# The first stage of a two-block kernel: its conditioning products taken from rounded halves of the weights

## The chip, the cores and the metric

The program runs on one core of a Trainium2 chip. The metric is the device time of one execution in microseconds, the median of the runs shown. On the core, TensorE (PE) multiplies out of SBUF into PSUM, VectorE (DVE) and ScalarE (ACT) do elementwise work, GpSimd (POOL) does nothing in the stage concerned, and SyncE (SP) issues most of the transfers, which 16 DMA engines carry out. Each engine runs its own list of instructions in order and waits on semaphores.

## The reference, cut to what matters

The reference is a transformer-like chain: an attention layer, a recurrent layer, and a second block. The stage that changes prepares the first two layers. It computes the conditioning of both layers and the normalised, modulated input of the first:

```python
def adaln(cond, ada_w, ada_b):
    m = jax.nn.silu(cond) @ ada_w + ada_b
    return jnp.split(m, 3, axis=-1)

def modulate(x, gain, shift, scale):
    return rms_norm(x, gain) * (1 + scale) + shift

def attn_layer(x, ctx, c, c_ctx, norm_g, ada_w, ada_b, w_in, ...):
    shift, scale, gate = adaln(c, ada_w, ada_b)
    shift_c, scale_c, gate_c = adaln(c_ctx, ada_w, ada_b)
    u = modulate(x, norm_g, shift[:, None], scale[:, None]) @ w_in
    ...
```

`cond` is one row of 1024 numbers for the latent tokens and one for the context tokens, so `silu(cond) @ ada_w` is a product of 2 rows with a 1024 by 3072 matrix. It is done twice, for `attn_ada_w` and for `rec_ada_w`. There are 1024 latent tokens and 256 context tokens of width 1024, in float32.

## The kernel before, in words

The program is a row of stages with a barrier between them. The first is `front_stage`; the next, `gemm("g1")`, multiplies the modulated tokens by `attn_w_in`. Nothing of g1 is issued before the front stage has ended.

**Weights.** The two conditioning matrices come in 16 chunks of 128 rows by 3072 columns (1536 KB), 8 for `attn` and then 8 for `rec`, into a ring `w` of four buffers. SP issues chunk c once PE has used chunk c-4 (`w_used`). The ten token tiles `xs[m]` (128 by 1024) are issued between them. For each chunk, PE does six products (L165): the stationary operand is `sc[:, k, :]`, the two silu columns, and 512 columns of the float32 weights move past it into `row[n][0:2]`. These `row` tiles take six of the eight PSUM banks.

**First phase, the `attn` chunks.** While PE works on them, ACT squares and sums the token tiles (L221), DVE makes the inverse roots, and then scales the ten tiles (L283).

**`results(a)`.** When a layer's eight chunks are in, DVE copies each of the six rows to `rb` (L265), two buffers. PE turns the first four into columns by four transposes each (L175) and spreads the last two over 128 partitions with `sel` (L180). DVE then makes `modA`, `modB` (L268 to L271) and adds to the gate (L279). `results(0)` is for `attn`, `results(1)` for `rec`.

**Second phase, the `rec` chunks.** The table `slots` in the code puts token tiles ahead of chunks: no tile ahead of the first, one ahead of the next, two ahead of the one after, and so on in turn. `flip_x(m)` transposes a token tile by eight transposes into `pt[0]` and `pt[1]` (L192), and waits until both halves of the tile before it have left `pt`. ACT modulates the first half (L234) and rounds it (L238), DVE modulates the second half (L290), rounds it (L48) and makes both low parts (L53). `results(1)` waits for the low parts of all ten tiles.

## Time and profile before

| | us |
|---|---|
| median of 3 runs | 5128.11 (5126.58 to 5156.59) |
| the profiled execution, its own time | 5132.08 |
| its span, first to last instruction | 5130.3 |
| PE busy | 4459.7 (87%) |
| first product of the first stage starts | 11.27 |
| last instruction of the first stage on DVE starts | 141.74 |
| first product of g1 starts | 154.52 |

The busy time of an engine is read per stretch: a high share over the whole span says nothing of the first 155 us. PEclk is the granted clock of TensorE as a share of 2.4 GHz, so 0.50 is its level of 1.2 GHz and 1.00 is 2.4 GHz. A matmul on float32 operands leaves two records in the trace. A transpose leaves one, and so does a matmul on operands that were rounded first (written `F32R` in the code); the trace prints both kinds as f32. Two later stages give rows for comparison: the one after g1 (`attn_prep_stage`), in which TensorE is half idle, and the output projections (`project_stage`, line 2629), which multiply rounded operands.

### The profile page before, as it was taken

How to read it: one execution, taken by the hardware profiler on the slowest of the kernel's cores; microseconds unless marked ns; L12 is line 12 of the kernel's file. 1: busy time of each engine (PE TensorE's matmuls, PEld its weight loads, DVE VectorE, ACT ScalarE, POOL GpSimd, SP SyncE). 2: the span in 40 equal slices, each digit the busy share in tenths (PEclk: the TensorE clock that was granted, in tenths of full speed). 3: DMA queues.
4: the chain of work that ended last, by engine and by line, in shares of the span. 5: the costliest groups of instructions: out<-in, count | busy, mean ns of one | idle time of the engine just before them, and what ended most of it. 6: DMA issues, size and time to landing. Idle time of an engine off the chain costs nothing. (4 is left out here: it accounts for less than half of the span.)

```text
span 5130.3 us, 66670 instructions
## 1 busy us (share of the span) xinstructions
PE 4459.7 (87%) x25309; PEld 3742.1 (73%) x25309; DVE 2235.8 (44%) x3938; ACT 1482.0 (29%) x3162; POOL 854.8 (17%) x834
## 2 busy tenths in 40 slices
PE   8899269799779898799999987998698788899998
PEld 2899158799579892499999982444588566788786
DVE  3111457333431215677777755546511545111134
ACT  2111135465431113322222224001411454222133
POOL 0000045110000281343444436000000000000000
PEclk9999579899889997799999997998899899999999
DMA  7222353110422464411111114022223422111121
GB/s 294 81 82 74 115 126 71 34 40 6 153 88 88 139 226 171 142 38 28 44 44 38 43 41 151 25 94 94 91 96 104 126 81 83 58 49 45 41 84 68
DMA packets 290864, 448.20 MB, mean 87 GB/s; under 512 B 76436, under 2 KB 211702, under 8 KB 286049
## 3 DMA queue, kind: packets, MB, share of 16 engines
q1 hardware_dynamic: 290314, 439.62, 26.9%
q10 hardware_dynamic: 288, 5.07, 0.3%
q8 instruction: 166, 2.72, 0.2%
q14 instruction: 96, 0.79, 0.0%
HBM read 320.33 MB, written 129.27 MB: 88 GB/s over the span
## 5 line engine op out<-in xcount | busy, mean ns | idle before, releaser
L379 PE MATMUL g_acc<-g_wh,l_x_high 128*128 128x416 f32 (+2 forms) x1856 | 636.4, 343 | 59.8 <-DVE g_wl L53 59.8
L379 PE MATMUL g_acc<-g_wh,l_x_low 128*128 128x416 f32 (+2 forms) x1856 | 635.1, 342 | 0.0
L379 PE MATMUL g_acc<-g_wl,l_x_high 128*128 128x416 f32 (+2 forms) x1856 | 634.2, 342 | 0.0
L1499 POOL TENSOR_TENSOR scan_X<-scan_GA,scan_masks 64x256 f32<-64x256 f32 x480 | 361.5, 753 | 236.9 <-ACT scan_GA L1427 202.3
L379 PEld LDWEIGHTS g_acc<-g_wh,l_x_high 128*128 128x128 f32 x1856 | 350.8, 189 | 68.2 <-DVE g_wl L53 47.2
L446 DVE COPY g_o<-g_acc 128x416 f32<-128x416 f32 (+2 forms) x116 | 65.5, 565 | 706.7 <-PE g_acc L379 706.7
L379 PEld LDWEIGHTS g_acc<-g_wl,l_x_high 128*128 128x128 f32 x1856 | 351.6, 189 | 4.9
L379 PEld LDWEIGHTS g_acc<-g_wh,l_x_low 128*128 128x128 f32 x1856 | 350.9, 189 | 4.2
L3111 POOL TENSOR_TENSOR g_x<-g_x,g_o 128x512 f32<-128x512 f32 x8 | 11.1, 1395 | 1924.5 <-ACT g_o L3049 1924.4
L433 ACT COPY g_o<-g_acc 128x416 f32<-128x416 f32 (+2 forms) x116 | 56.4, 486 | 867.7 <-PE g_acc L379 867.7
L2895 PE MATMUL ffi_acc<-l4a_x_high,ffi_wh 128*128 128x512 f32 x704 | 274.7, 390 | 12.9 <-DVE ffi_wl L53 12.9
L2895 PE MATMUL ffi_acc<-l4a_x_low,ffi_wh 128*128 128x512 f32 x704 | 274.6, 390 | 0.0
L2895 PE MATMUL ffi_acc<-l4a_x_high,ffi_wl 128*128 128x512 f32 x704 | 274.3, 390 | 0.0
L53 DVE TENSOR_TENSOR ffi_wl<-ffi_w,ffi_wh 128x1024 fp32r<-128x1024 f32 x44 | 53.9, 1225 | 392.2 <-ACT ffi_wh L2905 392.2
L1297 PE MATMUL scan_bank<-scan_T,scan_X 128*128 128x64 f32 x1600 | 206.1, 277 | 19.3 <-DVEq L1608 11.8
L1297 PEld LDWEIGHTS scan_bank<-scan_T,scan_X 128*128 128x128 f32 x1600 | 191.1, 192 | 26.9 <-POOL scan_X L1499 25.4
L1305 PE MATMUL scan_bank<-scan_Pm,scan_TT 128*128 128x64 f32 x1600 | 195.6, 276 | 0.0
L1305 PEld LDWEIGHTS scan_bank<-scan_Pm,scan_TT 128*128 128x128 f32 x1600 | 188.4, 193 | 0.0
L1435 ACT COPY scan_Pm<-scan_bank 128x256 f32<-128x256 f32 x200 | 74.4, 372 | 383.0 <-PE scan_bank L1297 383.0
L1778 POOL TENSOR_TENSOR g_cu<-g_cu,g_ctaps 128x1536 f32<-128x1536 f32 x24 | 86.3, 3598 | 558.1 <-DMA g_cu<-s_U 557.9
L53 DVE TENSOR_TENSOR g_wl<-g_w,g_wh 128x832 fp32r<-128x832 f32 (+2 forms) x104 | 101.5, 1039 | 156.6 <-ACT g_wh L430 156.6
L2895 PEld LDWEIGHTS ffi_acc<-l4a_x_high,ffi_wh 128*128 128x128 f32 x704 | 132.6, 188 | 40.8 <-issue 13.3
(480 smaller groups left out, 9805.7 us busy)
## 6 DMA issues: line engine op xcount, KB each, us to landing
scan_F<-s_FE SPq DMA_DIRECT2D x160, 192.0 KB, 3.7
s_U<-g_o SPq DMA_DIRECT2D x120, 208.0 KB, 2.0
s_FE<-feat_f SPq DMA_DIRECT2D x10, 2304.0 KB, 7.8
ffi_w<-in_w_ffn_in SPq DMA_DIRECT2D x44, 512.0 KB, 3.8
g_cu<-s_U SPq DMA_DIRECT2D x24, 768.0 KB, 5.5
g_w<-in_attn_w_in SPq DMA_DIRECT2D x8, 1664.0 KB, 7.0
pj_o<-s_O SPq DMA_DIRECT2D x26, 512.0 KB, 4.5
front_w<-in_attn_ada_w SPq DMA_DIRECT2D x8, 1536.0 KB, 11.1
```

The costliest lines, as they stand in the source:

```text
L53: return eng.tensor_tensor(to, src, hi.bitcast(F32), ALU.subtract)
L379: mm = pe.matmul(acc[r][:, 0:wn], xT[x][:, k, m * P:(m + 1) * P], v[b][:, k, :], start=(k == 0 and n == 0), stop=(k == kt - 1 and n == 2))
L433: nc.scalar.copy(o[m % R][:, :], acc[m % R][:, 0:wn]).then_inc(emptied[m % R], 1)
L446: dve.tensor_copy(o[m % R][:, :], acc[m % R][:, 0:wn]).then_inc(emptied[m % R], 1)
L1297: mm = pe.matmul(b[1][:, h * C:(h + 1) * C], X[d][:, l, h, :], T[d][:, h, :], start=True, stop=True)
L1305: mm = pe.matmul(b[1][:, 256 + h * C:256 + (h + 1) * C], TT[d][n % 2][:, h, :], Pm[d][:, h, :], start=True, stop=True)
L1435: nc.scalar.copy(flat(Pm[d][:, :, :]), b[1][:, 0:256]).then_inc(s["p_out"], 1)
L1499: pool.tensor_tensor(X[d][HALF[b], l, :, HALF[b]], GA[d][HALF[b], :, :], lev(d, l)[HALF[b], :].unsqueeze(1).to_broadcast([C, NP2, C]), ALU ...
L1778: link(pool.tensor_tensor(u[:, :, :], u[:, :, :], self.taps[c % 2][:, :, :], ALU.mult))
L2895: mm = pe.matmul(acc[b][2 * u + h][:, :], v[u][:, k, :], xT[x][:, k, h * 512:(h + 1) * 512], start=(k == 0 and n == 0), stop=(k == KT - 1 ...
L3111: pool.tensor_tensor(x[m][:, 0, :], x[m][:, 0, :], o[m][:, 0, :], ALU.add).then_inc(out_a, 1)
```

## The change

The conditioning products are taken in rounded form. Each chunk is loaded as two halves of 1536 columns, ring of four halves. ACT rounds a half into `wh[h]` and DVE subtracts to get `wl[h]`, two buffers of each. The silu operand becomes four columns, `sc4`: two high and two low parts. Every 512 columns then take two rounded products, `sc4` with `wh` and `sc4` with `wl`, in place of one in full form, into four PSUM rows. The transposes of `results` become products with `pair`, a 4 by 2 matrix that adds the high and low rows. SP's load of a half waits for DVE's subtraction (`w_low`) of the half four before it, no longer for PE. The diff, cut to its core:

```diff
-    RING = 4
+    RING, HC = 4, 3 * D // 2
...
-        w = [st.sb(f"w{r}", [P, 3 * D]) for r in range(RING)]
+        w = [st.sb(f"w{r}", [P, HC]) for r in range(RING)]
+        wh = [st.sb(f"wh{r}", [P, HC], F32R) for r in range(2)]
+        wl = [st.sb(f"wl{r}", [P, HC], F32R) for r in range(2)]
...
+        sc4 = st.sb("sc4", [P, KT, 4], F32R)
+        pair = st.sb("pair", [4, 2])
...
                 def load_w(c):
                     pre, k = chunks[c]
-                    if c >= RING:
-                        sp.wait_ge(w_used, c - RING + 1)
-                    sp.dma_start(w[c % RING][:, :], ap[pre + "_ada_w"][0][k * P:(k + 1) * P, :]).then_inc(w_in[c % RING], 16)
+                    for h in range(2):
+                        q = 2 * c + h
+                        if q >= RING:
+                            sp.wait_ge(w_low, q - RING + 1)
+                        sp.dma_start(w[q % RING][:, :], ap[pre + "_ada_w"][0][k * P:(k + 1) * P, h * HC:(h + 1) * HC]).then_inc(w_in[q % RING], 16)
...
-                for c in range(RING):
-                    load_w(c)
+                load_w(0)
+                load_w(1)
                 for m in range(0, NT, 2):
                     load_x(m)
                     load_x(m + 1)
-                    load_w(RING + m // 2)
+                    load_w(2 + m // 2)
...
                 def chunk(c):
                     pre, k = chunks[c]
-                    pe.wait_ge(w_in[c % RING], 16 * (c // RING + 1))
-                    for n in range(6):
-                        mm = pe.matmul(row[n][0:2, :], sc[:, k, :], w[c % RING][:, n * 512:(n + 1) * 512], start=(k == 0), stop=(k == KT - 1))
-                    mm.then_inc(w_used, 1)
+                    for h in range(2):
+                        q = 2 * c + h
+                        pe.wait_ge(w_low, q + 1)
+                        for n in range(3):
+                            to = row[3 * h + n][0:4, :]
+                            pe.matmul(to, sc4[:, k, :], wh[h][:, n * 512:(n + 1) * 512], start=(k == 0), stop=False)
+                            mm = pe.matmul(to, sc4[:, k, :], wl[h][:, n * 512:(n + 1) * 512], start=False, stop=(k == KT - 1))
+                        mm.then_inc(w_used, 1)
...
-                            mm = pe.transpose(pt[1][:, 2 * (4 * n + q):2 * (4 * n + q) + 2], rb[:, n % 2, q * P:(q + 1) * P], ident[0:2, 0:2])
+                            mm = pe.matmul(pt[1][:, 2 * (4 * n + q):2 * (4 * n + q) + 2], rb[:, n % 2, q * P:(q + 1) * P], pair[:, :], start=True, stop=True)
...
+                def split(c):
+                    for h in range(2):
+                        q = 2 * c + h
+                        act.wait_ge(w_in[q % RING], 16 * (q // RING + 1))
+                        if q >= 2:
+                            act.wait_ge(w_used, q - 1)
+                        nc.scalar.copy(wh[h][:, :], w[q % RING][:, :]).then_inc(w_high, 1)
...
+                split(0)
+                split(1)
+                for m in range(0, NT, 2):
+                    squares(m)
+                    squares(m + 1)
+                    split(2 + m // 2)
                 act.wait_ge(ms_ready, 1)
                 nc.scalar.activation(ss[:, 1, :], ss[:, 0, :], ACT.Sqrt).then_inc(rt_ready, 1)
+                split(2 + NT // 2)
...
+                split(KT)
                 act.wait_ge(modded, 1)
...
+                    for c, ms in slots.items():
+                        if m == ms[0]:
+                            split(KT + c)
                     act.wait_ge(flipped, 2 * m + 1)
...
+                def split(c):
+                    for h in range(2):
+                        q = 2 * c + h
+                        dve.wait_ge(w_high, q + 1)
+                        if q >= 2:
+                            dve.wait_ge(w_used, q - 1)
+                        low(dve, wl[h][:, :], w[q % RING][:, :], wh[h][:, :]).then_inc(w_low, 1)
+
+                for c in range(2 + NT // 2):
+                    split(c)
                 dve.wait_ge(squared, 2 * NT)
...
                 for m in range(NT):
                     dve.tensor_scalar(xs[m][:, :], xs[m][:, :], ss[:, 1, m:m + 1], None, ALU.mult).then_inc(xn_ready, 1)
+                split(KT - 1)
                 results(0)
+                split(KT)
...
+                    for c, ms in slots.items():
+                        if m == ms[0]:
+                            split(KT + c)
                     dve.wait_ge(flipped, 2 * m + 2)
```

How the lists of instructions move is shown at three places. In them, a row is a line of the code, the operation, the tiles written and read, the shape and the semaphores it waits for.

First place, DVE from the last gate additions of `results(0)` into the second phase, before:

```order
L279 TENSOR_TENSOR la_gate_attn<-la_gate_attn,front_row 128x512
L290 TENSOR_SCALAR front_x<-front_pt,la_modA_attn,la_modB_attn 128x128 [waits front_flipped]
L290 TENSOR_SCALAR front_x<-front_pt,la_modA_attn,la_modB_attn 128x128 x3
L48 CAST l_x_high<-front_x 128x4x128 [waits front_half_b]
L53 TENSOR_TENSOR l_x_low<-front_x,l_x_high 128x4x128 [waits front_seq]
L53 TENSOR_TENSOR l_x_low<-front_x,l_x_high 128x4x128 [waits front_high_a]
L290 TENSOR_SCALAR front_x<-front_pt,la_modA_attn,la_modB_attn 128x128 [waits front_flipped]
```

and now:

```order
L326 TENSOR_TENSOR la_gate_attn<-la_gate_attn,front_row 128x512
L53 TENSOR_TENSOR front_wl<-front_w,front_wh 128x1536 [waits front_w_used,front_w_high] x4
L342 TENSOR_SCALAR front_x<-front_pt,la_modA_attn,la_modB_attn 128x128 [waits front_flipped]
L342 TENSOR_SCALAR front_x<-front_pt,la_modA_attn,la_modB_attn 128x128 x3
L48 CAST l_x_high<-front_x 128x4x128 [waits front_half_b]
L53 TENSOR_TENSOR l_x_low<-front_x,l_x_high 128x4x128 [waits front_seq]
L53 TENSOR_TENSOR l_x_low<-front_x,l_x_high 128x4x128 [waits front_high_a]
L53 TENSOR_TENSOR front_wl<-front_w,front_wh 128x1536 [waits front_w_used,front_w_high] x2
L342 TENSOR_SCALAR front_x<-front_pt,la_modA_attn,la_modB_attn 128x128 [waits front_flipped]
L342 TENSOR_SCALAR front_x<-front_pt,la_modA_attn,la_modB_attn 128x128 x3
L48 CAST l_x_high<-front_x 128x4x128 [waits front_half_b]
```

The subtractions of two chunks (four halves) now stand ahead of the first token tile, and two more stand ahead of the next.

Second place, DVE around the roots and the scalings at the end of the first phase, before:

```order
L252 TENSOR_TENSOR front_ss<-front_ss 128x10 [waits front_squared]
L253 TENSOR_SCALAR front_ss<-front_ss 128x10 [waits front_seq]
L255 RECIPROCAL front_ss<-front_ss 128x10 [waits front_rt_ready]
L283 TENSOR_SCALAR front_x<-front_x,front_ss 128x1024 [waits front_seq]
L283 TENSOR_SCALAR front_x<-front_x,front_ss 128x1024 x9
L265 COPY front_rb<-front_row 2x512 [waits front_summed]
L265 COPY front_rb<-front_row 2x512
L265 COPY front_rb<-front_row 2x512 [waits front_flip] x4
```

and now:

```order
L53 TENSOR_TENSOR front_wl<-front_w,front_wh 128x1536 [waits front_w_high] x2
L53 TENSOR_TENSOR front_wl<-front_w,front_wh 128x1536 [waits front_w_used,front_w_high] x12
L299 TENSOR_TENSOR front_ss<-front_ss 128x10 [waits front_squared]
L300 TENSOR_SCALAR front_ss<-front_ss 128x10 [waits front_seq]
L302 RECIPROCAL front_ss<-front_ss 128x10 [waits front_rt_ready]
L330 TENSOR_SCALAR front_x<-front_x,front_ss 128x1024 [waits front_seq]
L330 TENSOR_SCALAR front_x<-front_x,front_ss 128x1024 x9
L53 TENSOR_TENSOR front_wl<-front_w,front_wh 128x1536 [waits front_w_used,front_w_high] x2
L312 COPY front_rb<-front_row 4x512 [waits front_summed]
L312 COPY front_rb<-front_row 4x512
L312 COPY front_rb<-front_row 4x512 [waits front_flip] x4
```

Fourteen subtractions, seven chunks, stand ahead of the roots, and the last `attn` chunk's two stand between the scalings and the copies of `results(0)`.

Third place, PE at the start of the second phase, before:

```order
L165 MATMUL front_row<-front_w,front_sc 2x512 [waits front_w_in0,front_gated]
L165 MATMUL front_row<-front_w,front_sc 2x512 x5
L192 MATMUL front_pt<-main_ident,front_x 128x128 [waits front_modded,front_xn_ready]
L192 MATMUL front_pt<-main_ident,front_x 128x128 x7
L165 MATMUL front_row<-front_w,front_sc 2x512 [waits front_w_in1]
L165 MATMUL front_row<-front_w,front_sc 2x512 x5
```

and now:

```order
L174 MATMUL front_row<-front_wh,front_sc 4x512 [waits front_w_low,front_gated]
L175 MATMUL front_row<-front_wl,front_sc 4x512
L174 MATMUL front_row<-front_wh,front_sc 4x512
L175 MATMUL front_row<-front_wl,front_sc 4x512
L174 MATMUL front_row<-front_wh,front_sc 4x512
L175 MATMUL front_row<-front_wl,front_sc 4x512
L174 MATMUL front_row<-front_wh,front_sc 4x512 [waits front_w_low]
L175 MATMUL front_row<-front_wl,front_sc 4x512
L174 MATMUL front_row<-front_wh,front_sc 4x512
L175 MATMUL front_row<-front_wl,front_sc 4x512
L174 MATMUL front_row<-front_wh,front_sc 4x512
L175 MATMUL front_row<-front_wl,front_sc 4x512
```

The six products of a chunk have become twelve, in two groups of six, and each group has a wait of its own, on the subtraction and no longer on the transfer.

## Rows read from the trace of the kernel before

**Rows 1.** The page, its span and busy shares of each engine.

```profile
span 5130.3 us, 66670 instructions
PE 4459.7 (87%) x25309; PEld 3742.1 (73%) x25309; DVE 2235.8 (44%) x3938; ACT 1482.0 (29%) x3162; POOL 854.8 (17%) x834
```

**Rows 2.** Busy time by stretch, first stage (length, engines, PEclk, DMA share).

```profile
core 0: us, PE busy (x) PEld busy (x) DVE busy (x) ACT busy (x) POOL busy (x), PEclk, DMA share, GB/s
11.20:54.00 42.80, 42.71 (x96) 8.24 (x96) 1.55 (x5) 14.49 (x42) 0.00 (x0) 1.00 1.01 418
54.00:59.60 5.60, 0.00 (x0) 0.00 (x0) 5.60 (x9) 0.00 (x0) 0.00 (x0) 0.89 1.05 426
59.60:71.70 12.10, 9.58 (x25) 4.54 (x26) 7.04 (x15) 0.00 (x0) 0.00 (x0) 0.50 1.01 428
71.70:78.90 7.20, 7.20 (x13) 1.18 (x14) 0.00 (x0) 0.00 (x0) 0.00 (x0) 0.74 1.06 365
78.90:130.60 51.70, 46.98 (x164) 14.98 (x163) 30.61 (x70) 21.22 (x50) 0.00 (x0) 1.00 0.40 146
130.60:142.50 11.90, 8.86 (x24) 3.85 (x24) 6.95 (x14) 0.00 (x0) 0.00 (x0) 0.62 0.00 0
```

**Rows 3.** Timeline of PE in the first stage: start, length, line, tiles, count.

```profile
11.27 42.71 PE L165 MATMUL front_row<-front_w,front_sc 128*2 128x512 f32 x96 [5.11 <-DMA front_w<-in_attn_ada_w]
...
61.72 1.18 PE L175 MATMUL front_pt<-main_ident,front_rb 2*128 2x2 f32 x8 [0.17 <-DVE front_rb L265]
63.07 7.19 PE L180 MATMUL front_row<-front_rb,front_sel 2*128 2x512 f32 x8 [0.17 <-DVE front_rb L265]
71.64 7.19 PE L165 MATMUL front_row<-front_w,front_sc 128*2 128x512 f32 x12 [1.38 <-DVE la_gate_attn L279]
...
79.78 5.31 PE L165 MATMUL front_row<-front_w,front_sc 128*2 128x512 f32 x12
```

**Rows 4.** Timeline of PE in a later projection: rounded products of 512 columns.

```profile
4341.04 0.39 PE L2629 MATMUL pj_acc<-pj_wh,l4a_x_high 128*128 128x512 f32 x1
4341.26 0.39 PE L2629 MATMUL pj_acc<-pj_wl,l4a_x_high 128*128 128x512 f32 x1
```

**Rows 5.** Groups by line and shape: casts and subtractions, mean ns.

```profile
L430 ACT CAST g_wh<-g_w 128x832 fp32r<-128x832 f32 x48 | 39.0, 889 | 37.9 <-DMA g_w<-in_attn_w_in 25.5 <-DMA g_w<-in_rec_w_in 12.5
...
L2905 ACT CAST ffi_wh<-ffi_w 128x1024 fp32r<-128x1024 f32 x44 | 46.4, 1054 | 275.0 <-PE ffi_acc L2895 266.1 <-DMA ffi_w<-in_w_ffn_in 8.9
...
L53 DVE TENSOR_TENSOR ffi_wl<-ffi_w,ffi_wh 128x1024 fp32r<-128x1024 f32 x44 | 53.9, 1225 | 392.2 <-ACT ffi_wh L2905 392.2
...
L1106 DVE TENSOR_TENSOR feat_s<-feat_s,feat_u 128x1664 f32<-128x1664 f32 x10 | 18.9, 1892 | 0.3
```

**Rows 6.** Timeline of DVE: scalings, copies, and two token tiles in a row.

```profile
53.01 6.72 DVE L283 TENSOR_SCALAR front_x<-front_x,front_ss 128x1024 f32<-128x1024 f32 x10
...
59.64 3.98 DVE L265 COPY front_rb<-front_row 2x512 f32<-2x512 f32 x6
...
86.16 1.37 DVE L290 TENSOR_SCALAR front_x<-front_pt,la_modA_attn,la_modB_attn 128x128 f32<-128x128 f32 x4 [3.11 <-PE front_pt L192]
...
89.23 1.36 DVE L290 TENSOR_SCALAR front_x<-front_pt,la_modA_attn,la_modB_attn 128x128 f32<-128x128 f32 x4
```

**Rows 7.** Who waited for whom, first 170 us: total, times, longest.

```profile
DVE front_x L290 <- PE front_pt L192: 25.6, 7, 8.3
```

**Rows 8.** DMA issues of the first 170 us: count, size, time to landing.

```profile
front_w<-in_attn_ada_w SPq DMA_DIRECT2D x8, 1536.0 KB, 11.1
```

**Rows 9.** Short stretches, columns as in Rows 2: what PE did and the clock.

```profile
58.00:60.00 2.00, 0.00 (x0) 0.00 (x0) 2.00 (x4) 0.00 (x0) 0.00 (x0) 0.60 1.04 430
74.00:76.00 2.00, 2.00 (x4) 0.34 (x3) 0.00 (x0) 0.00 (x0) 0.00 (x0) 0.64 0.98 317
560.00:570.00 10.00, 4.14 (x17) 3.35 (x18) 5.77 (x12) 1.69 (x3) 0.00 (x0) 0.50 0.48 172
4310.00:4320.00 10.00, 6.46 (x23) 5.50 (x24) 4.04 (x8) 5.95 (x18) 0.00 (x0) 0.66 0.14 56
```

27 lines of the change are left out of this document (16 added, 11 removed).

## The prediction

> **What bounds the kernel now.** The page comes first. PE is busy for 87% of a span of 5130.3 us [rows 1], but the change touches only the first stage, 155 us at the head, so that share says little. The busy times by stretch divide that stage [rows 2]. In the first phase, 11.2 to 54.0, PE is busy throughout and the DMA engines are full too (share 1.01, 418 GB/s). From 54.0 to 59.6 only DVE works, at the ten scalings. From 59.6 to 71.7 `results(0)` runs with PEclk 0.50. From 78.9 to 130.6, the second phase, PE is busy for 46.98 of 51.70 us, DVE for 30.61 and ACT for 21.22, and the DMA share is 0.40. `results(1)` ends the stage. PE's timeline gives the pace of a chunk: twelve records in 5.1 to 5.3 us at full clock, 7.19 us for the chunk that starts while the clock is low [rows 3]. The waits show the other side: DVE spent 25.6 us in seven waits for PE's transposes [rows 7]. So TensorE bounds the second phase, and what matters is how much room the other two engines have there.
>
> **What the change takes away.** A chunk of full products takes 42.71 / 8 = 5.34 us at most by its record, 42.71 us for 96 records with the last one's tail, or 5.1 by the starts [rows 3]. Two rounded products of 512 columns start 0.22 to 0.23 us apart at full clock [rows 4], so twelve take 2.7 us. At 1.2 GHz they would take 5.4. PE is relieved of 2.4 to 2.6 us for each chunk at full clock, some 20 us over the eight of the second phase.
>
> **What it adds on ACT.** 32 casts of 1536 columns. The casts of 832 and of 1024 columns take 889 and 1054 ns [rows 5], 0.86 ns for a further column, so one takes 1.49 us. Fourteen of them beside the squares make 14.5 + 20.9 = 35 us in a phase of 43 us [rows 2]: it fits. Fourteen in the second phase (its first chunk's two are done before it) make 21.2 + 20.9 = 42 of some 60 us: it fits.
>
> **What it adds on DVE.** 32 subtractions of 1536 columns. Between the rows of 1024 columns (1225 ns) and of 1664 (1892 ns) [rows 5] the line gives 1.76 us. In the first phase DVE was all but idle (1.55 us of 42.8) [rows 2], so fourteen of them, 25 us, are hidden. Elsewhere they are not:
>
> 1. *The last `attn` chunk.* Its two subtractions stand behind the scalings. Chunks 0 to 6 and the ten token tiles are 15.9 MB in units of the page (7 x 1536 + 10 x 512 KB; the size of a chunk from [rows 8]); at 418 GB/s they are in by about 45 us, and the casts and subtractions of chunk 6 end near 48.5. Roots add 1 us, the scalings 6.7 [rows 6], so 56.3; then 3.5 of subtraction and the last half's six products, 1.4 or, as PE has been idle by then, 2.7. `results(0)` starts near 62.5, not 59.6: **+2.9**. Bounds: 0 (the chunk earlier than I think) and +6.
> 2. *The sums in `results`.* Sixteen transposes become sixteen full products, two records in place of one. Eight transposes, two copies' worth, took 1.18 us at low clock [rows 3]; now about 2.2, that is 1.1 for each copy against DVE's own 0.66 (six copies in 3.98 us, [rows 6]). PE and no longer DVE paces four copies: 4 x 0.44 = **+1.7** for `results(0)` and, where the clock starts higher, **+1** for `results(1)`. Bounds 0 and 2 each. The spreading products (7.19 us at low clock, [rows 3]) have four rows to read in place of two, and I cost that at nothing: the eight records are paced by 512 columns.
> 3. *The second phase on DVE.* From the last gate addition of `results(0)` DVE must do 16 subtractions, 28.2 us, and ten token tiles of 3.07 us each by the starts of two in a row (86.16 and 89.23, [rows 6]), 30.7 us. That is 58.9 us with no waiting, against 59.0 that the phase takes now from 71.6 to 130.6. The 21 us that PE gives up are less than needed: DVE had 51.7 - 30.6 = 21.1 us free there and is given 28.2, of which 3.5 fall ahead of it. Where two token tiles follow each other DVE still waits for PE's transposes, three pairs at about 0.5 us. **+1.5**. DVE is the bound now, and the 25.6 us of waiting are filled with subtraction.
>
> **Transfers.** The ring holds two chunks in place of four. In the first phase a chunk with two token tiles is 2.5 MB, 6.2 us at 418 GB/s, and in that time ACT has 3.0 of casts and 2.9 of squares (14.49 us for ten tiles, [rows 2]), DVE 3.5: the transfers stay the bound and the ring does not run dry. In the second phase DVE's period for a chunk is 3.5 + 1.25 x 3.1 = 7.4 us, and a load has nearly two periods, 14.8 us; landing took 11.1 us with four in the queue [rows 8]. I cost it at nothing, with up to 2 us a chunk as the other bound.
>
> **The clock.** PE will be idle more often. After 54.0 it went idle at full clock, and 58 to 60 shows a mean of 0.60; the first chunk after `results(0)` ran at half clock until 74 to 76, with a mean of 0.64 [rows 9]. In the stage after g1, where PE is busy 4.14 of 10 us in bursts, the clock is 0.50 throughout; in a projection with 6.46 of 10 us it is 0.66 [rows 9]. The second phase will have 2.7 us of products and 1.25 x 1.1 us of transposes in 7.4 us, between these two. At half clock a chunk's products take 5.4 us, and these reach DVE by the two buffers `wh`, `wl`: after a pair of token tiles the chunk starts late, ACT's next cast waits for its use, and DVE for the cast. All at low clock I put this at 8 us, 1 us a chunk (bounds 0 and 10), and half of the stretches low at **+4**. In the first phase the low clock would be hidden (5.4 of 6.2 us); **+1** for its tail.
>
> The sum: 2.9 + 1.7 + 1 + 1.5 + 4 + 1 = 12 us. The profiled execution took 5132.08 us, so it would be 5144; it lies 4 us above the median of three, 5128.11, and for the median I forecast **5140 us**. What follows the stage is the same and starts from the same barrier, idle clock included.
>
> **The rivals.**
>
> *TensorE's saving comes through.* If DVE's work fell into its waits, the second phase would be shorter by the 20 us taken from PE, and the time 5128 - 20 + 5.6 (items 1 and 2) = 5114. For it: PE is the engine without gaps now. Against: 28.2 us do not fit into 21.1. 10%.
>
> *Low clock for the whole stage.* Item 3 at its full 8 us and 2.7 more in the first phase's tail, then 5128 + 7 + 11 = 5146 us. For it, the 0.50 with 41% busy; against it, that twelve products at half clock would keep PE busy for 90% of a period, which raises the clock again. The Trainium skill (TensorE: Matmul & The Clock Gate, in its part on transposes) says that transposes do not count as activity for the gate; by that rule only the products would, and it would speak for this rival. No row here separates the two. 22%.
>
> *The shorter ring starves the casts*, the mechanism that would make this clearly slower than before. Place: second phase, SP's wait for `w_low`, beside the copy of the attention's bias table (`REP`), which ACT issues there. It decides once a half takes longer than two periods, 14.8 us, from issue to landing. Priced at 2 us on each of eight chunks and 4 in the first phase: 5140 + 20 = 5160 us. For it: four chunks could be ahead before, now two. Against: a DMA share of 0.40. 12%.
>
> *The four-column products do not run at the rounded pace.* At two records of 0.43 us each, a chunk would cost 10.3 us, 16 x 5.1 = 82 us more: 5210 us. Against: the rounded products of [rows 4] run at 0.23 us for 512 columns; but they have 128 stationary columns. 2%.
>
> **How the numbers follow.** The forecast has 50%; 4% is left for what I don't see. The likeliest own range is 5128 to 5152, from the bounds of items 1 to 3. The range for 8 in 10 takes in low clock and most of the starved ring, and the scatter of the runs, whose highest was 28 us above their median: 5122 to 5164. The saving on TensorE lies below it. A measurement of this kernel can tell 1%, about 51 us, from no change; only the last rival passes that. Faster 1%, within 97%, slower 2%.
>
> **What would show it.** Right: DVE with hardly any wait for transposes in the second phase and busy above 95% of it; the subtraction at 1.76 us, the cast at 1.49; the first copy of `results(0)` at 62 to 63 us, that of `results(1)` at 137 to 142; g1's first product at 161 to 170, not 154.5. Wrong: waits of ACT's casts for `w` in the second phase (the ring), PE without gaps at a chunk of 10 us (the pace), or a first product of g1 before 154 (then subtraction went into DVE's waits after all).

## The result and the profile after

The changed kernel takes **5149.09 us** (median of nine runs, from 5145.15 us up; one of them, 6012.14 us, stands apart: the median of the other eight is 5148.41, and the ratio leaves it out), the kernel before, in nine runs, 5128.48 us: a ratio of **1.003, 95% interval 1.0016 to 1.0044** (the two medians alone would give 1.004). It is slower by 0.3 to 0.4%, inside the 1% called no change; the forecast was 5140, its range 5122 to 5164. The profiled execution took 5150.04 us, span 5148.3, against 5132.08 and 5130.3.

What follows g1's first product is the same code in all kernels and took 4964.4 (e2) to 4982.0 us (e12) in the fourteen profiled executions. So all experiments are read from five points of the stage in the timelines: the start of the first copy of `results(0)` on VectorE, the end of the last gate addition of `results(0)`, the same two of `results(1)`, and g1's first product. In microseconds:

| kernel | first copy | results(0) takes | second phase takes | results(1) takes | g1 starts | ratio of runs to before, 95% |
|---|---|---|---|---|---|---|
| before | 59.64 | 11.95 | 59.16 | 11.68 | 154.52 | |
| after | 65.10 | 13.29 | 67.22 | 15.17 | 173.51 | 1.003 (1.0016 to 1.0044) |
| e1_first_only | 65.26 | 13.95 | 58.67 | 11.67 | 161.84 | 1.0004 (0.9994 to 1.0014) |
| e2_second_only | 64.44 | 10.65 | 67.06 | 15.48 | 169.84 | 1.002 (1.0009 to 1.0031) |
| e3_no_low | 61.55 | 13.24 | 47.84 | 13.02 | 147.92 | 0.9976 (0.9967 to 0.9986) |
| e4_filled | 64.10 | 15.10 | 70.37 | 12.33 | 174.30 | 1.0039 (1.0025 to 1.0053) |
| e5_transposes | 64.16 | 11.80 | 67.04 | 11.84 | 167.15 | 1.0071 (1.0054 to 1.0088) |
| e6_gpsimd_half | 64.84 | 14.48 | 64.96 | 12.41 | 169.08 | 1.0037 (1.0017 to 1.0058) |
| e7_order | 62.13 | 15.04 | 67.12 | 15.36 | 172.65 | 1.0026 (1.0016 to 1.0036) |
| e8_all | 64.64 | 11.95 | 68.47 | 11.23 | 168.67 | 1.0048 (1.0031 to 1.0065) |
| e9_late_table | 62.28 | 15.03 | 63.35 | 15.02 | 168.17 | 1.0016 (1.0002 to 1.0031) |
| e10_mixed | 55.33 | 11.63 | 52.95 | 11.67 | 143.94 | 0.9973 (0.9957 to 0.999) |
| e11_ring5 | 65.19 | 13.73 | 66.18 | 15.05 | 172.62 | 1.0025 (1.0009 to 1.0041) |
| e12_load_order | 56.75 | 11.02 | 58.73 | 11.68 | 150.26 | 0.999 (0.9979 to 1.0002) |

The change moved g1's start by **19.0 us**: 5.5 at the first copy, 1.3 in `results(0)`, 8.1 in the second phase, 3.5 in `results(1)` and 0.6 between the last gate addition and g1. That is the whole 18 us between the two profiled executions.

Each row of the table is one execution, and parts that an edit did not touch show how far it can be trusted. Where the first phase is the change's (after, e1, e4, e5, e6, e11), the first copy is at 64.10 to 65.26. `results(0)` with the products by `pair` and nothing added (after, e1, e3, e4, e6, e11) takes 13.24 to 15.10. The second phase of the change (after, e2, e5) takes 67.04 to 67.22.

The busy times by stretch of the kernel after answer to [rows 2]: time, then busy time (instructions) of PE, PEld, DVE, ACT and POOL, granted clock, DMA share, GB/s.

```profile
11.20:54.00 42.80, 27.79 (x84) 7.63 (x84) 26.83 (x22) 32.37 (x55) 0.00 (x0) 0.88 1.02 413
54.00:65.10 11.10, 5.28 (x12) 1.33 (x12) 7.31 (x8) 4.45 (x4) 0.00 (x0) 0.56 0.81 301
65.10:78.40 13.30, 11.24 (x40) 6.54 (x40) 7.17 (x15) 1.44 (x1) 0.00 (x0) 0.63 0.46 175
78.40:84.00 5.60, 3.79 (x9) 1.12 (x10) 3.34 (x2) 0.97 (x1) 0.00 (x0) 0.50 0.92 285
84.00:145.60 61.60, 38.07 (x168) 19.21 (x166) 54.27 (x84) 40.04 (x64) 0.00 (x0) 0.82 0.51 174
145.60:160.80 15.20, 13.03 (x40) 8.36 (x40) 7.17 (x14) 0.00 (x0) 0.00 (x0) 0.56 0.01 1
```

From 84.0 to 145.6, all but the head of the second phase, DVE works for 54.27 of 61.60 us, 88%, and PE for 38.07. The engines have changed places, but DVE is not at the 95% forecast. The groups of that phase give the prices (mean ns in front of the last bar), the second number of the rows after the bar is idle time ahead of them:

```profile
L53 DVE TENSOR_TENSOR front_wl<-front_w,front_wh 128x1536 fp32r<-128x1536 f32 x16 | 27.6, 1755 | 7.9 <-ACT front_wh L232 6.8 <-PE front_row L175 1.0
L232 ACT CAST front_wh<-front_w 128x1536 fp32r<-128x1536 f32 x14 | 20.5, 1476 | 24.9 <-PE front_row L175 21.6 <-DMA front_w<-in_rec_ada_w 3.0
L342 DVE TENSOR_SCALAR front_x<-front_pt,la_modA_attn,la_modB_attn 128x128 f32<-128x128 f32 x40 | 13.6, 404 | 1.0 <-PE front_pt L202 1.0
```

1755 and 1476 ns against the forecast 1.76 and 1.49 us. DVE's waits for transposes, 25.6 us before [rows 7], are 1.0 now. What took their place is 7.9 us of waiting ahead of the subtractions themselves. DVE's timeline shows where (start, duration, and in brackets the idle time before it with its releaser):

```profile
51.25 6.72 DVE L330 TENSOR_SCALAR front_x<-front_x,front_ss 128x1024 f32<-128x1024 f32 x10
57.88 3.42 DVE L53 TENSOR_TENSOR front_wl<-front_w,front_wh 128x1536 fp32r<-128x1536 f32 x2
65.10 1.28 DVE L312 COPY front_rb<-front_row 4x512 f32<-4x512 f32 x2 [3.80 <-PEq L179]
...
84.53 1.76 DVE L53 TENSOR_TENSOR front_wl<-front_w,front_wh 128x1536 fp32r<-128x1536 f32 x1 [2.79 <-ACT front_wh L232]
87.09 1.76 DVE L53 TENSOR_TENSOR front_wl<-front_w,front_wh 128x1536 fp32r<-128x1536 f32 x1 [0.80 <-ACT front_wh L232]
...
93.27 3.62 DVE L53 TENSOR_TENSOR front_wl<-front_w,front_wh 128x1536 fp32r<-128x1536 f32 x2 [1.34 <-ACT front_wh L232]
...
100.29 1.37 DVE L342 TENSOR_SCALAR front_x<-front_pt,la_modA_attn,la_modB_attn 128x128 f32<-128x128 f32 x4 [0.33 <-PE front_pt L202]
...
104.41 1.76 DVE L53 TENSOR_TENSOR front_wl<-front_w,front_wh 128x1536 fp32r<-128x1536 f32 x1 [0.97 <-PE front_row L175]
```

The last two waits, 1.3 us together, come back at each of the three pairs of token tiles. And the same places on PE, with the sums of `results(1)`:

```profile
59.69 0.59 PE L174 MATMUL front_row<-front_wh,front_sc 128*4 128x512 f32 x1 [6.66 <-DVE front_wl L53]
60.08 0.63 PE L175 MATMUL front_row<-front_wl,front_sc 128*4 128x512 f32 x1
...
65.83 4.21 PE L185 MATMUL front_pt<-front_pair,front_rb 4*128 4x2 f32 x32 [0.86 <-DVE front_rb L312]
69.91 7.17 PE L190 MATMUL front_row<-front_rb,front_sel 4*128 4x512 f32 x8
80.22 0.59 PE L174 MATMUL front_row<-front_wh,front_sc 128*4 128x512 f32 x1 [3.14 <-DVE front_wl L53]
...
98.31 1.94 PE L202 MATMUL front_pt<-main_ident,front_x 128*128 128x128 f32 x8 [6.97 <-DVE front_x L342]
...
146.43 6.00 PE L185 MATMUL front_pt<-front_pair,front_rb 4*128 4x2 f32 x32 [2.33 <-DVE front_rb L312]
```

Rounded products started 0.39 to 0.43 us apart while the clock was 0.50, as after the gap of 6.66 us, and 0.22 to 0.24 apart at 1.00: four stationary columns run at the pace of [rows 4]. The spreading products took 7.17 us with four rows, 7.19 with two [rows 3]: they do cost nothing.

The 32 records of L185 are the same in both results and took 4.21 and 6.00 us. The clock beside them, in stretches of 2 us:

```profile
66.00:68.00 2.00, 2.00 (x19) 2.00 (x20) 1.24 (x3) 0.54 (x1) 0.00 (x0) 1.00 0.07 27
70.00:72.00 2.00, 2.00 (x4) 0.96 (x4) 1.29 (x5) 0.00 (x0) 0.00 (x0) 0.50 0.00 0
...
146.00:148.00 2.00, 1.57 (x12) 1.60 (x13) 1.40 (x3) 0.00 (x0) 0.00 (x0) 0.87 0.00 0
148.00:150.00 2.00, 2.00 (x11) 2.00 (x11) 0.84 (x2) 0.00 (x0) 0.00 (x0) 0.50 0.04 8
```

It fell from 1.00 to 0.50 at about 69 us, and again at about 147.5, while the records show PE busy all but throughout, 11.08 of 11.10 us from 66.0 and 12.97 of 13.00 from 146.4. In e6, whose clock stayed at 1.00 until 149, the same records of `results(1)` took 3.73 us; in e2, where it was at 0.50 from 144 on, 6.30 us.

### The profile page after: what moved, and what is told of

It reads as the page before. It is cut to its first block and busy times, and to the rows that moved or that the text cites. A ratio compares the mean times of both kernels' runs of the same rounds, so it can differ in the third digit from the quotient of the medians.

```text
span 5148.3 us, 66880 instructions
## 1 busy us (share of the span) xinstructions
PE 4444.8 (86%) x25341; PEld 3753.0 (73%) x25341; DVE 2297.0 (45%) x3973; ACT 1527.9 (30%) x3194; POOL 854.2 (17%) x834
```

## Experiments

**One phase at a time** (e1_first_only, e2_second_only). `FIRST` is 0 or 16; a half that is not rounded is multiplied straight from `w`, and the sums of a modality in full form use transposes of two rows.

```diff
+        def rounded(q):
+            return FIRST <= q < FIRST + 2 * KT
...
+                        if not rounded(q):
+                            pe.wait_ge(w_in[q % RING], 16 * (q // RING + 1))
+                            for n in range(3):
+                                mm = pe.matmul(row[3 * h + n][0:2, :], sc[:, k, :], w[q % RING][:, n * 512:(n + 1) * 512], start=(k == 0), stop=(k == KT - 1))
+                            mm.then_inc(w_used, 1)
+                            continue
```

> The change in the first phase alone: the attn chunks in rounded form, the rec chunks in full form (two columns, transposes), halves and a ring of four halves for both. My account puts +5.5 us before the first copy of results(0) and +1.3 us inside results(0) on the first phase; the second phase then takes its 59 us again. Expected: first copy of results(0) near 65, of results(1) near 137.5, first product of g1 near 161.5, about 5135 us. The rival, that the ring of two chunks in place of four starves the second phase, expects the second phase 5 us or more above 59, so g1 after 166.

> The other part alone: attn chunks in full form, rec chunks in rounded form, same halves and ring. My account expects results(0) to begin at about 59.6 and to take 12 us as before, the second phase to take 67 us (subtractions on VectorE, plus its waits for casts), results(1) 15 us, g1's first product near 167, about 5141 us. If the cost came mainly from the late start of results(0), g1 would begin below 160.

Each phase carries its own cost. With only the first rounded, the first copy is at 65.26 as in the full change and the second phase, in full form from halves and a ring of four of them, takes 58.67 us: halving the loads costs nothing there. g1 starts at 161.84 (161.5 expected). With only the second rounded, that phase takes 67.06 us, the change's 67.22. What I had not expected is e2's first copy at 64.44 us, 4.8 later than before, with no subtraction ahead of it; so g1 starts at 169.84 and not near 167. Its PE timeline:

```profile
41.05 5.31 PE L182 MATMUL front_row<-front_w,front_sc 128*2 128x512 f32 x12 [1.03 <-DMA front_w<-in_attn_ada_w]
47.39 5.31 PE L182 MATMUL front_row<-front_w,front_sc 128*2 128x512 f32 x12 [1.03 <-DMA front_w<-in_attn_ada_w]
56.29 8.02 PE L182 MATMUL front_row<-front_w,front_sc 128*2 128x512 f32 x12 [3.58 <-DMA front_w<-in_attn_ada_w]
```

Each chunk waits 1.03 us for its transfer and chunk 7 3.58 us, after which it runs cold, 8.02 us in place of 5.31. The diff moves chunk 7's load behind those of the biases (four of 512 KB, about 5 us at 413 GB/s). That this order is the cause is read from the trace; e12 moves the load back only together with other loads. In the full change this is hidden behind the scalings: its casts of chunk 7 start at 54.17, the subtractions only at 57.88.

**No subtractions** (e3_no_low): it leaves out the low parts. SP's wait for a free buffer moves from the subtraction to the cast with them, so the ring is also free sooner.

```diff
-                        pe.wait_ge(w_low, q + 1)
+                        pe.wait_ge(w_high, q + 1)
-                            mm = pe.matmul(to, sc4[:, k, :], wl[h][:, n * 512:(n + 1) * 512], start=False, stop=(k == KT - 1))
+                            mm = pe.matmul(to, sc4[:, k, :], wh[h][:, n * 512:(n + 1) * 512], start=False, stop=(k == KT - 1))
```

> The changed kernel without VectorE's subtractions of the weights (the low parts are left out, and the second product of each pair reads the high part again, so TensorE and ScalarE do the same work). If VectorE bounds the second phase, it falls from 67 us to 45 to 50 us and g1 begins near 150, about 5125 us. If TensorE's low clock and its waits bound it, the phase stays above 60 us.

```profile
74.80:122.60 47.80, 36.80 (x176) 18.82 (x176) 31.43 (x70) 40.21 (x64) 0.00 (x0) 0.88 0.65 224
```

With TensorE's new work, ScalarE's casts and a ring of the same size in place, the second phase falls from 67.22 to 47.84 us, and g1 starts at 147.92, as expected. Besides VectorE's work the edit takes away one hand-over for each half and frees the ring sooner; e11 prices a longer ring at 1.0 us, the hand-over alone no run prices. So the subtractions, the waits on them included, set the phase's length in the change; without them ACT, busy 40.21 of 47.80 us, comes next. TensorE's saving is real and not reachable while VectorE pays for it.

**TensorE kept warm** (e4_filled): three products of a zero operand behind each half of the second phase, 24 ahead of the second tile of a pair and ahead of `results(1)`.

```diff
+                        if c >= KT:
+                            idle(3)
...
-                    for m in slots.get(c - KT, []):
+                    for i, m in enumerate(slots.get(c - KT, [])):
+                        if i:
+                            idle(24)
                         flip_x(m)
```

> The changed kernel with products of a zero operand in TensorE's gaps of the second phase: 3 behind each half, 24 ahead of the second tile of each pair and 24 ahead of results(1); they add nothing. If the low clock is what costs the second phase beyond VectorE's own 59 us, the granted clock rises from 0.79 to above 0.95, the phase falls from 67 to about 62 us and results(1) from 15.2 to about 12.5, together 8 us less than the changed kernel, about 5141 us. If VectorE alone bounds it, the phase stays at 67 us within 1 us; if the fillers get in the way, it grows.

```profile
79.00:149.00 70.00, 67.00 (x319) 29.64 (x320) 57.76 (x87) 40.77 (x64) 0.00 (x0) 0.95 0.53 177
149.60:161.90 12.30, 10.19 (x40) 5.79 (x40) 7.13 (x14) 0.00 (x0) 0.00 (x0) 0.71 0.01 2
```

The clock rose from 0.79 (78.4 to 145.6 in the kernel after) to 0.95 in the phase and from 0.56 to 0.71 in `results(1)`, which took 12.33 us in place of 15.17. The three waits of 0.89 to 0.97 us ahead of the subtractions at the pairs went. The phase itself did not shorten, since DVE waited 5.06 us at its end for the last fillers; without that it would be 65.3. From this I estimate that the low clock costs about 2 us in the phase (67.22 - 65.3) and 2.8 in `results(1)` (15.17 - 12.33), 5 in all, where I had put +4 in the phase alone. The 8 us of the expectation did not come: what the fillers gave in `results(1)` they took at the end of the phase, and g1 starts at 174.30, no earlier than in the change.

**The sums by transposes** (e5_transposes): four rows transposed, and two more additions.

```diff
-                            mm = pe.matmul(pt[1][:, 2 * (4 * n + q):2 * (4 * n + q) + 2], rb[:, n % 2, q * P:(q + 1) * P], pair[:, :], start=True, stop=True)
+                            mm = pe.transpose(pt[1][:, 4 * (4 * n + q):4 * (4 * n + q) + 4], rb[:, n % 2, q * P:(q + 1) * P], ident[0:4, 0:4])
```

> The changed kernel with the sixteen products by `pair` in results taken back to transposes of four rows (one record each in place of two), and the high and low columns added on VectorE afterwards by two small additions. If the pair products are what lengthened results, results(0) falls from 13.3 to about 12.3 us and results(1) from 15.2 to about 12.3, g1 begins near 169.6 in place of 173.5, about 5145 us. If it is the low clock of TensorE alone, results(1) stays above 14 us.

```profile
65.50 0.40 PE L185 MATMUL front_pt<-main_ident,front_rb 4*128 4x4 f32 x4 [0.19 <-DVE front_rb L312]
```

Four transposes take 0.40 us and wait for DVE's copies, not the other way round. Both results take 11.8 us, as before; against the change that is 1.5 and 3.3 us. g1 starts 6.4 us earlier, 0.9 of it at the first copy, which the edit does not touch. The timed runs do not follow: 5146.34 us profiled, the other three 5163 to 5170, with a granted clock of 0.918 over the whole program in the first and 0.913 to 0.915 in the others. Nothing in the stage explains them, no second profile shows where those 20 us lie, and this stays open; the landmark is the evidence for the edit, the time is not.

**Half of the subtractions on GpSimd** (e6_gpsimd_half): from chunk 8 on the second half of each chunk.

```diff
+            @block.gpsimd
+            def _(pool):
+                for q in range(2 * KT + 1, 4 * KT, 2):
+                    pool.wait_ge(w_high, q + 1 - 0)
+                    pool.wait_ge(w_used, q - 1)
+                    low(pool, wl[1][:, :], w[q % RING][:, :], wh[1][:, :]).then_inc(w_lowp, 1)
```

> The changed kernel with every second subtraction of the second phase on GpSimd, which is idle there. An elementwise operation on 1536 columns took GpSimd 3.6 us in the trace of before, eight of them 29 us. If VectorE's list bounds the phase, 8 x 1.76 = 14 us go from it and the phase falls from 67 to 52 to 55 us (ScalarE has 41 us), g1 near 160, about 5136 us. If it is bound by the hand-over between the engines through two buffers, or if GpSimd slows VectorE down, it stays above 60 us.

VectorE was rid of 8 x 1.755 = 14 us of subtraction, yet the phase, 64.96 us, gained only 2.3 and g1 starts at 169.08: the expectation's last sentence, not its forecast. Its ten casts of the token tiles took 17.9 us in place of 4.3 and ate 13.6 of them (the phase's groups):

```profile
L48 DVE CAST l_x_high<-front_x 128x512 fp32r<-128x512 f32 x10 | 17.9, 1794 | 0.3
```

Two rows of GpSimd and the casts of VectorE beside them, from the two timelines:

```profile
87.22 3.47 POOL L53 TENSOR_TENSOR front_wl<-front_w,front_wh 128x1536 fp32r<-128x1536 f32 x1 [17.44 <-ACT front_wh L240]
96.61 3.43 POOL L53 TENSOR_TENSOR front_wl<-front_w,front_wh 128x1536 fp32r<-128x1536 f32 x1 [5.93 <-ACT front_wh L240]
```

```profile
88.53 2.44 DVE L48 CAST l_x_high<-front_x 128x512 fp32r<-128x512 f32 x1
...
97.79 2.54 DVE L48 CAST l_x_high<-front_x 128x512 fp32r<-128x512 f32 x1
...
102.97 0.43 DVE L48 CAST l_x_high<-front_x 128x512 fp32r<-128x512 f32 x1
```

The cast that has GpSimd beside it ends within 0.3 us of GpSimd's end (90.97 against 90.69; 100.33 against 100.04), the one that has not takes 0.43 us. The same holds for all seven of the ten casts that have GpSimd beside them: their starts lie 1.2 to 2.6 us behind GpSimd's, their ends 0.28 or 0.29 us behind its end. That is the picture of an instruction that waits, not of one that runs slowly.

**Another order of the list** (e7_order): chunk 7's subtractions ahead of the eighth scaling, chunk 8's inside `results(0)`, ahead of the gate additions.

```diff
                 for m in range(NT):
+                    if m == 7:
+                        split(KT - 1)
...
+                        if a == 0 and h == 0:
+                            split(KT)
```

> The changed kernel with two places of VectorE's list moved: the last attn chunk's subtractions ahead of the last three scalings, the first rec chunk's ahead of the gate additions of results(0), where VectorE waits for TensorE. If my account of the late start holds, the first copy of results(0) comes at about 63 in place of 65.1, the second phase takes about 63.5 us in place of 67.2, g1 begins near 168, about 5143 us. If the last chunk's transfer sets that start, it stays at 65.

The first copy came 3.0 us earlier (2 expected), and then the gain was lost: g1 starts at 172.65, not near 168. `results(0)` took 15.04 us, because chunk 8's subtractions stand in its list now and the sums ran at low clock (5.95 us for the pair products). The second phase stayed at 67.12 though 3.5 us of work had left it. ScalarE's timeline shows why:

```profile
90.82 1.47 ACT L232 CAST front_wh<-front_w 128x1536 fp32r<-128x1536 f32 x1 [5.27 <-DMA front_w<-in_rec_ada_w]
```

Chunk 10's first half arrived 5.27 us after ScalarE was free for it, and VectorE's subtraction of it waited 3.96 us. The head of the phase is a chain, chunk 8's products, then a cast, then a subtraction, with a transfer beside it; work taken from VectorE there turns into waiting.

**The table's copy later** (e9_late_table): e7_order, and the 4864 KB copy of the bias table is issued only ahead of token tile 8.

```diff
-                act.wait_ge(modded, 1)
-                act.wait_ge(table_in, 32)
-                act.dma_start(REP, PADD.unsqueeze(0).to_broadcast([HD, HEADS, PADR, P])).then_inc(table_out, 16)
...
+                    if m == 8:
+                        act.wait_ge(table_in, 32)
+                        act.dma_start(REP, PADD.unsqueeze(0).to_broadcast([HD, HEADS, PADR, P])).then_inc(table_out, 16)
```

> The kernel of e7_order (chunk 7's subtractions ahead of the eighth scaling, chunk 8's ahead of the gate additions of results(0)), and besides ScalarE issues the copy of the attention's bias table, 4864 KB, only ahead of token tile 8 instead of right behind results(0). Theory: in e7_order the cast of chunk 10 waited 5.27 us for its half, because the table's copy shares the DMA engines with the loads at 85 to 100 us; without it beside them the wait falls under 1.5 us and the second phase, 67.12 us there, becomes 63 to 64.5; the first copy of results(0) stays at 62.1, that of results(1) comes at 140 to 141.5, g1's first product at 168 to 169.5, the time near 5140 us. Rival one, the ring of two chunks alone keeps the transfer late (it is issued only when the subtraction two chunks earlier is done): the wait stays above 4 us and the phase at 66 to 67.5. Rival two, the copy collides later: a wait of 2 us or more for a transfer turns up at the casts of chunks 14 and 15, and the phase is 65 to 67.

ScalarE's waits from 76 to 150 us, e7_order first (us in total, times, longest):

```profile
ACT front_wh L232 <- PE front_row L175: 20.7, 7, 16.5
ACT front_x L265 <- PE front_pt L202: 9.7, 3, 3.7
ACT front_wh L232 <- DMA front_w<-in_rec_ada_w: 5.8, 2, 5.3
```

```profile
ACT front_wh L232 <- PE front_row L175: 21.3, 7, 16.5
ACT front_x L265 <- PE front_pt L202: 11.1, 3, 3.7
```

The wait for the transfer is gone. In e7 the copy, issued at 70.3, had landed at 90.4, 0.4 us ahead of the cast that had waited. The phase is 63.35 us, 3.8 shorter, g1 starts at 168.17: all three as the theory had them. The median of ten runs, 5145.72 us, is not the 5140 expected; the profiled execution took 5141.08. The two rivals fall: the ring of two chunks was long enough once the copy was not beside it, and there was no later collision (the copy is issued at 124.8 us, when all chunks have been asked for).

**A ring of five halves** (e11_ring5), nothing else changed.

```diff
-    RING, HC = 4, 3 * D // 2
+    RING, HC = 5, 3 * D // 2
```

> The changed kernel with a ring of five halves in place of four, and nothing else. Theory (VectorE's work and the order of its list set the end, the transfers only the 1.3 to 2.8 us that they show in the waits): the waits for transfers in the second phase go, the phase falls from 67.2 to 65 to 66.5 us, g1's first product comes at 171.5 to 173.5. Rival (the halved ring is what the change costs): the second phase falls to 62 or less, the first copy of results(0) to 62, and g1's first product to 165 or earlier.

66.18 us against 67.22, g1 at 172.62: the theory's range, but the waits for transfers did not all go. ScalarE still waited 2.12 us for the second half of chunk 10 (in the change 2.64 and 0.39 us for its two halves); VectorE's wait there fell from 1.34 to 0.53 us. The rival, that the halved ring is what the change costs, would have had g1 at 165 or earlier.

**All three of the earlier edits** (e8_all): GpSimd from chunk 7 on, transposes, the other order.

> All of it together: transposes in results, every second subtraction on GpSimd from the last attn chunk on, and the two places of the list moved. First copy of results(0) near 62.5, second phase near 48 us, results(1) 12, g1 near 147, in place of 154.5 before the change: about 5121 us, 7 below the kernel before. If the parts hide each other, above 5128 us.

g1 at 168.67, not 147, and no earlier than with e5's edit alone. `results(0)` takes 11.95 us, but the second phase 68.47, not 48: VectorE's casts wait for GpSimd (mean 1692 ns), and its subtractions wait 9.7 us for ScalarE's casts, which wait up to 5.6 us for the same transfer of chunk 10 as in e7. What the edits save on VectorE's list does not add up.

**Rounded only where VectorE has room** (e10_mixed): four of the eight chunks of the second phase, none of the first. Besides this it has a ring of five halves, sums by transposes and another order of the loads.

```diff
+        ROUNDED = [2 * c + h for c in (KT + 1, KT + 3, KT + 5, KT + 7) for h in range(2)]
...
+                load_w(KT - 1)
                 for pre in ("attn", "rec"):
...
+                            if q in ROUNDED:
+                                pe.matmul(to, sc4[:, k, :], wh[h][:, ns], start=(k == 0), stop=False)
+                                mm = pe.matmul(to, sc4[:, k, :], wl[h][:, ns], start=False, stop=(k == KT - 1))
+                            else:
+                                mm = pe.matmul(to, sc[:, k, :], w[q % RING][:, ns], start=(k == 0), stop=(k == KT - 1))
```

> Rounded halves only where VectorE has room: the attn chunks and the rec chunks 8, 10, 12 and 14 are multiplied in full form (a stationary operand of four columns, two of them zero), the rec chunks 9, 11, 13 and 15 as two rounded products; a ring of five halves; the sums by transposes of four rows and two additions; the load of chunk 7 ahead of the loads of the biases. Theory: four chunks save TensorE 4 x 2.5 = 10 us in the second phase and cost VectorE 4 x 3.5 = 14 us, which fit into the 21 us that it had free before; so the phase falls from 59.2 to 50 to 53 us. With no subtraction behind the scalings the first copy of results(0) is at 60 to 61, both results take 11.7 to 12.2, the first copy of results(1) comes at 123 to 126, g1's first product at 147 to 149.5 against 154.5 before: 5121 to 5124 us, a ratio of 0.998 to 0.999. Rival, the ring is short as in e2_second_only, where full halves waited 1 us for each chunk and chunk 7 ran cold: the first copy of results(0) at 63 to 64.5, waits of TensorE for its halves in the second phase of 1 us a chunk, g1's first product at 153 or later and no gain. A second rival, the halves handed from TensorE to the casts and back: the phase at 56 or more though no engine is full.

```profile
55.30:67.00 11.70, 8.99 (x24) 3.92 (x24) 7.31 (x17) 2.94 (x2) 0.00 (x0) 0.60 1.05 433
67.00:119.90 52.90, 46.21 (x176) 16.87 (x176) 43.84 (x78) 29.60 (x56) 0.00 (x0) 0.93 0.66 233
119.90:131.60 11.70, 8.96 (x24) 3.92 (x24) 7.30 (x16) 0.00 (x0) 0.00 (x0) 0.61 0.00 0
```

The second phase is 52.95 us (50 to 53 expected), with PE at 46.2, DVE at 43.8 and the clock at 0.93: work is divided so that neither is full. The first copy came at 55.33, earlier than the 60 to 61 expected, so g1 starts at 143.94 and not at 147 to 149.5, 10.6 us ahead of the kernel before. The time is 5119.23 us against 5134.46 beside it, 0.9973 (0.9957 to 0.999). It beats the kernel before by less than the 1% called no change, though the interval lies below 1.

**Only the order of the loads** (e12_load_order), in the kernel before: e10's order, everything in full form with whole chunks.

```diff
-                for c in range(RING):
-                    load_w(c)
+                load_w(0)
+                load_w(1)
                 for m in range(0, NT, 2):
                     load_x(m)
                     load_x(m + 1)
-                    load_w(RING + m // 2)
+                    load_w(2 + m // 2)
+                load_w(KT - 1)
```

> The kernel before with one thing of e10_mixed: the order of the loads. Two chunks of weights are issued ahead of the first two token tiles in place of four, and a chunk behind each pair of tiles, chunk 7 last, then the biases. All products in full form, the ring of four whole chunks. Theory: the first copy of results(0), which came at 59.64 us in the kernel before and at 55.33 in e10_mixed, hung on the scalings, and these on the last token tile; with the tiles 6 to 8 us earlier it hangs on chunk 7's load instead and comes at 55 to 56 us; the second phase stays at 59.2 us and g1's first product comes at 149.5 to 151, about 5124 us. Then 4 of the 10.6 us by which e10_mixed is ahead at that landmark are the order's and 6 the four rounded chunks'. Rival: the gain at the first copy in e10_mixed needs halves of chunks and their ring, in which TensorE starts on a chunk when half of it has landed; then the first copy comes at 57.5 us or later here and g1's at 152.5 or later.

```profile
45.59 6.72 DVE L284 TENSOR_SCALAR front_x<-front_x,front_ss 128x1024 f32<-128x1024 f32 x10
56.75 3.67 DVE L266 COPY front_rb<-front_row 2x512 f32<-2x512 f32 x6 [4.44 <-PEq L170]
```

The scalings start at 45.59 in place of 53.01 [rows 6], and the first copy waits for TensorE and no longer for them: 56.75, between the two expectations, and g1 at 150.26. So of e10's 10.6 us at that point 4.3 are the order's, and 6.3 belong to the rest of e10: 5.8 of it lie in the second phase, with the rounded chunks, the remainder is not divided further among the halves, their ring and the sums. The time, 0.999 (0.9979 to 1.0002), can't tell it from no change, and its span, 5132.3 us, is not shorter: from g1's first product on that execution took 4982.0 us, the kernel before 4975.8.

## Why the prediction was right, and where its terms were off

The sign, the size to within what can be told apart, and the main mechanism held: VectorE became the bound of the second phase, TensorE's saving fell into waits, and the time lies 9 us above the forecast. The sum was 12 us, the stage shows 19, and the marks that I had set inside the stage were missed on the late side: the first copy of `results(0)` at 65.10 (62 to 63), that of `results(1)` at 145.61 (137 to 142), g1's first product at 173.51 (161 to 170). That 5149 lies well inside 5122 to 5164 owes much to the width that I gave for the scatter of the runs. Its terms:

1. *The last `attn` chunk*, +2.9 and +1 for the clock: measured **+5.5**, inside the bounds. The scalings and subtractions ended at 61.3, 1.5 us behind my 59.8 (the scalings began at 51.25). I then counted "the last half's six products" at 2.7 us. But TensorE had started on the first half only at 59.69, cold, so both halves stood behind each other to 64.97, twelve products at 0.43. Both halves depend on subtractions that follow each other on DVE in 3.4 us, less than they take on a cold TensorE. e7, with the subtractions moved ahead, gave 3.0 of it back.
2. *The sums*, +1.7 and +1: measured **+1.3** and **+3.5**, the second above its bound of 2. e5 puts the price at 1.5 and 3.3. I assumed that the clock starts higher in `results(1)` and stays so. It did start at 1.00 but fell to 0.50 within 2 us, the mean was 0.56, and 32 records took 6.00 us against 4.21 in `results(0)`. Where the clock stayed up for longer, `results(1)` with the same products took 12.33 (e4) and 12.41 us (e6). So of the 3.5 us some 0.7 remain where the clock stays up, and 2.8 are the clock; and +1.3 in `results(0)` is near the low end: the same instructions took up to 15.10 there (e4).
3. *The second phase*, +1.5 and +4 for the clock: measured **+8.1**. The work was right, 57.61 us busy against 58.9 with the gaps between instructions. The waits were not: 8.8 us where the two terms held 5.5. Of these 3.6 stand at the head (the cast of chunk 9 waits for the use of `wh` by a cold chunk 8), 1.3 behind the transfer of chunk 10, and 3.9 at the three pairs. The head was in no term of the sum. e3 shows that the subtractions set the length, e4 suggests that the clock accounts for about 2 us (the term of +4 was for half of the stretches low, and by the mean of 0.79 two fifths of the phase were), e9 and e11 that transfers account for 1 in this order and 3.8 once something else is out of the way. "Busy above 95%" was wrong: it was 86% of the whole phase.
4. *The transfers*, costed at nothing, were near it in the change (e11: 1.0 us). But the starving rival had its place right: ScalarE's casts waited 3.0 us for `w` in the change, which I had listed as a sign of being wrong, and the table's copy did collide with the loads, for 5.27 us in e7. In the change most of it was hidden behind other waits.
5. Between the last gate addition and g1 0.6 us were added, not in the sum.

Of the rivals, the saving that comes through is refuted by the time itself, and e3 shows why: the saving comes only without the subtractions. The low clock for the whole stage, at 5146 us nearest to the result, is right in part: the clock was 0.50 from 70 to 86 us, again at 98 to 102, 114 to 120 and 132 to 136 (at each pair of token tiles, where PE had been idle for 5.3 to 7.0 us), and 1.00 between these, 0.79 over the phase and 0.56 in `results(1)`. Its price in the phase was too high if e4's estimate holds, about 2 us where the rival had 8. Whether transposes count for the clock, as that rival asked, no run here separates. The pace of four-column products at full clock was 0.22 to 0.24 us, so the last rival is out.

## What to carry to other kernels

When an edit trades time on the bounding engine for time on another, compare the whole addition with the other engine's free time in that stretch first, and apply the trade to as many steps as fit: rounding all sixteen chunks cost 19 us here, rounding four of them, in e10, gained about six. Price the next step of an engine that an edit leaves idle at its low clock, and with it everything that stands serially behind the restart, not only the last piece: here the gaps of 5.3 to 7.0 us were all followed by products 0.39 to 0.43 us apart in the change. A busy share is no proof of a high clock: it fell here in the middle of the sums. Work taken off one engine's list (e7) may only uncover the next wait, there for a transfer, so the experiment that matters removes both (e9).

## What the runs showed of the hardware

A VectorE cast of 128x512 from f32 to the rounded form, 0.43 us alone, took 2.3 to 2.5 us in e6 while GpSimd ran a subtraction of 128x1536 in SBUF, ending with it. The other way round, a GpSimd subtraction issued 0.5 us after one of VectorE took 4.59 us in place of 3.45 in the same run:

```profile
105.14 4.59 POOL L53 TENSOR_TENSOR front_wl<-front_w,front_wh 128x1536 fp32r<-128x1536 f32 x1 [5.09 <-ACT front_wh L240]
```

```profile
104.65 1.75 DVE L53 TENSOR_TENSOR front_wl<-front_w,front_wh 128x1536 fp32r<-128x1536 f32 x1
```

VectorE's subtraction ended 1.26 us after GpSimd's start, and GpSimd took 1.14 us longer than alone. VectorE's scalings out of PSUM were not touched (1.36 us for four beside it). The Trainium skill (SBUF — State Buffer, "SBUF: two separate sides") says that the two engines share a pair of ports under an exclusive lock, which a VectorE operation takes when it runs in a two-port mode or has two SBUF inputs against a GpSimd operation that reads SBUF, and that the loser blocks until the end. The trace agrees in both directions: the cast (0.43 us alone, 2.44 us beside GpSimd) ends with GpSimd, and GpSimd ends later by what was left of the subtraction, which has two inputs. In which mode the cast ran, the trace does not show. I had not weighed that rule when I wrote e6's expectation.

The sixteen small products of the sums are 32 records, two each, and took 3.73 us with the clock at 1.00 (`results(1)` of e6), 4.21 and 6.00 in the two results of the change, where it fell during them, and 6.30 in e2, where it fell about 1 us after their start; sixteen transposes are sixteen records, four of them in 0.40 us. In this chain of copy and product such work is priced by its records and by the clock, not by its two or four columns.
